# Attention order and page loading in a hybrid decoder layer: prompt first, all cache pages on SyncE

## The chip, the cores and the metric

The kernel runs on one core of one Trainium2 chip. The metric is device time in microseconds (us) of one execution of the whole program. A core has TensorE (PE, matmuls), VectorE (DVE), ScalarE (ACT), GpSimd (POOL) and SyncE (SP), each with its own instruction stream that runs in program order, and 16 DMA engines that move data between HBM and the on-chip memory SBUF. A stream waits on semaphores that other engines or finished transfers raise. SP, ACT and POOL issue transfers; each has a queue of its own.

## The reference

One decoder layer for 256 prompt rows and 64 sample rows (8 sequences of 8 tokens, each with 2048 cached tokens in 16 pages of 128). From the one projection `u = x @ w_in` three groups are computed side by side: a causal convolution, sparse attention, and retention. Then come the output projection, a norm and a mixture of 32 experts.

```python
kv_p = [prompt's own new rows];  kv_s = concat(cache[page_table], new rows)
cmp   = mean over blocks of 64 tokens of (cmp_k, cmp_v)          # compressed branch
p_cmp = softmax(q . k_cmp - slope * distance);  o_cmp = p_cmp . v_cmp
sel   = top-16 blocks by p_cmp summed over the head group        # selected branch
o_sel = softmax(q . k_sel - slope * distance) . v_sel
o_win = softmax(q . k_win - slope * distance) . v_win            # last 512 tokens
o     = g0 * o_cmp + g1 * o_sel + g2 * o_win
```

The prompt's attention needs nothing from the cache. The samples' attention needs, of every sequence, the 16 pages' compressed half (for the block means), the 16 pages' selected half, and a window of 512 rows.

## The kernel before

**Loads of the cache.** A page is two transfers of 128 KB: part 0 (the compressed keys and values) and part 1 (the selected ones). `page_loads` (lines 385 to 393) is a hardware loop of 4 rounds; each round reads 4 page numbers from SBUF into registers (line 388) and issues 4 transfers (line 391). SP runs `cmp_load(b)` for the 8 sequences into a buffer of two places, `cmp_slot[b % 2]`; from `b = 2` on it first waits until the means of sequence `b - 2` are done (`batch_means`). POOL meanwhile runs `sel_load(b)` and `window_load(b)` for b = 0 to 3 (lines 1950 to 1954). When all means are done, SP loads the selected pages of sequences 4 and 5 into the place of `cmp_slot`, and, after the first pair's output, those of 6 and 7. A window is one transfer of 512 KB. ACT's queue carries the weight tiles of the projection (23 of 512 KB, four ahead of TensorE).

**Order of the work.** TensorE projects 23 tiles (`proj`), turns some of them into rows (`rowsA` to `rowsD`), and then needs VectorE. VectorE, in its program order, sums the compressed pages of sequences 0 to 5 as they land (`cache_means`, lines 1333 to 1339), multiplies the convolution's gate (`conv_ready`), sums sequences 6 and 7, takes the rows, makes the prompt's block means (`pmean_ready`), the wide query matrix and the gates (lines 1357 to 1382). Then come the samples' attention for four pairs of sequences (`sw`, `sc`, `imp`, `vc`, `pt`, `o` are its PSUM jobs: scores, compressed scores, importance, values, turned weights, output), then the prompt's attention (`pcv`, `pc`, `ps`, `pct`, `ppt`, `po`), then retention, the output projection and the experts. POOL computes the convolution (240 steps, lines 1958 to 1966) once `conv_ready` and the rows `rowsC` of the third row tile are there, and then stores several outputs.

**Names the steps need.** PSUM has 8 banks; `jobs()` numbers every use, `full` waits until a bank holds its job, `freed` until it has been read, `close` ends one. `win`, `PT` (samples) and `Sp`, `PTp`, `pcT`, `vcp` (prompt) share the same SBUF bytes, from `X0` on. The last prompt job is `("po", 1, 3)`, the last sample job `("o", 3)`. The prompt's tables of distances are part of the constants `late`, which SP loads after `("o", 2)`.

Of the kernel before, what the change touches and what calls it, by code (L numbers as in the profile page):

```python
# [110 lines left out]
def jobs():  # L111
# [4 lines left out]
    out += [("sw", 0, c) for c in range(6)] + [("sc", 0), ("imp", 0), ("vc", 0)]  # L116
    for p in range(4):
        out += [("pt", p, q) for q in range(6)]
        if p < 3:
            out += [("sw", p + 1, c) for c in range(6)] + [("sc", p + 1)]  # L120
        out += [("o", p)]
        if p < 3:
            out += [("imp", p + 1), ("vc", p + 1)]
    out += [("pcv",)] + [("pc", qi, g) for qi in range(2) for g in range(2)]
    out += [("ps", 0, 0), ("ps", 0, 4)] + [("pct", qi, g) for qi in range(2) for g in range(2)]
    for n in range(9):
        if n < 7:
            out += [("ps", (n + 1) // 4, (n + 1) % 4), ("ps", (n + 1) // 4, (n + 1) % 4 + 4)]
        if n >= 1:
            out += [("po", (n - 1) // 4, (n - 1) % 4)]  # L130
        if n < 8:
            out += [("ppt", n // 4, n % 4), ("ppt", n // 4, n % 4 + 4)]
    for c in range(3):
# [12 lines left out]
def build(nc, A, O):  # L146
# [11 lines left out]
    with ctx:  # L158
# [116 lines left out]
        conv_t = Cut(C0 - NPR, C0).take(NPR)  # L275
        assert ru.at <= C0 - NPR and su.at <= C0 - NPR
# [39 lines left out]
        const_in, late_in, x_in, ids_in = sem("const_in"), sem("late_in"), sem("x_in"), sem("ids_in")  # L316
# [88 lines left out]
        def _(sp):  # L405
# [36 lines left out]
            full(sp, ("po", 1, 3))  # L442
# [92 lines left out]
        def _(pe):  # L535
# [38 lines left out]

            pe.wait_ge(qbd_ready, 1)
# [82 lines left out]

            job = ("pcv",)
            open_bank(pe, job)  # L660
            pe.wait_ge(pmean_ready, 1)
            close(turn(ps(job)[0:4, 0:128], cmp_p[:, 1]), job)

            def prompt_scores(qi, hh):
                i, g = hh % 4, hh // 4
                gp = slice(g * 64, g * 64 + 64)
                Kq = 128 * (qi + 1)
                job = ("ps", qi, hh)
                open_bank(pe, job)
                q = uT[gp, TQ + i, qi * 128:qi * 128 + 128]  # L670
                mm(ps(job)[:, 0:Kq], q, uT[gp, TSK, 0:Kq], True, True)
                close(mm(ps(job)[:, 256:256 + Kq], q, uT[gp, TWK, 0:Kq], True, True), job)


            for qi in range(2):
                for g in range(2):
                    job = ("pc", qi, g)
                    open_bank(pe, job)
                    gp = slice(g * 64, g * 64 + 64)
                    for i in range(4):  # L680
                        last = mm(ps(job)[:, 4 * i:4 * i + 4], uT[gp, TQ + i, qi * 128:qi * 128 + 128], cmp_p[gp, 0], True, True)
                    close(last, job)
            prompt_scores(0, 0)
            prompt_scores(0, 4)
            pe.wait_ge(pc_ready, 1)
            for qi in range(2):
                for g in range(2):
                    job = ("pct", qi, g)
                    open_bank(pe, job)
                    for k in range(4):  # L690
                        last = turn(ps(job)[0:4, k * 128:k * 128 + 128], pcs[:, 8 * qi + 4 * g + k])
                    close(last, job)

            def prompt_turn(n):
                qi, i = n // 4, n % 4
                for g in range(2):
                    m = 2 * n + g
                    job = ("ppt", qi, i + 4 * g)
                    open_bank(pe, job)
                    pe.wait_ge(p_scaled, m + 1)  # L700
                    for b2 in range(2):
                        for k in range(qi + 1):
                            c = (b2 * (qi + 1) + k) * 128
                            last = turn(ps(job)[:, c:c + 128], Sp[:, m % 4, b2, k * 128:k * 128 + 128])
                    close(last, job)

            def prompt_output(n):
                qi, i = n // 4, n % 4
                job = ("po", qi, i)
                open_bank(pe, job)  # L710
                for g in range(2):
                    m = 2 * n + g
                    gp = slice(g * 64, g * 64 + 64)
                    freed(pe, ("ppt", qi, i + 4 * g))
                    out = ps(job)[gp, 0:128]
                    mm(out, vcp[0:4, gp], pcT[0:4, 8 * qi + i + 4 * g], True, False)
                    for b2 in range(2):
                        for k in range(qi + 1):
                            last = mm(out, kvR[:, k, 3 + 2 * b2, gp], PTp[:, m % 4, b2 * (qi + 1) + k], False,
                                      b2 == 1 and k == qi)  # L720
                close(last, job)

            freed(pe, ("pcv",))
            for qi in range(2):
                for g in range(2):
                    freed(pe, ("pct", qi, g))
            for n in range(9):
                if n < 7:
                    prompt_scores((n + 1) // 4, (n + 1) % 4)
                    prompt_scores((n + 1) // 4, (n + 1) % 4 + 4)  # L730
                if n >= 1:
                    prompt_output(n - 1)
                if n < 8:
                    prompt_turn(n)
# [294 lines left out]
        def _(act):  # L1029
# [48 lines left out]
            def exp_s(p, n):  # L1078

                a, b = ((0, 576), (576, 2688))[n]  # L1080
                act.wait_ge(s_max, 2 * p + n + 1)
                SE.activation(S[:, a:b], S[:, a:b], ACT.Exp, bias=nmx[:, n + 1:n + 2],
                              accum_out=sums[:, n + 1:n + 2]).then_inc(s_exp, 1)

            def scale_s(p, n):
                a, b = ((0, 576), (576, 2688))[n]
                act.wait_ge(s_fac, 2 * p + n + 1)
                SE.activation(S[:, a:b], S[:, a:b], ACT.Copy, scale=fac[:, n + 1:n + 2]).then_inc(s_scaled, 1)  # L1088

            for p in range(4):  # L1090
                exp_s(p, 0)
                act.wait_ge(cmp_max, p + 1)
                SE.activation(st, st, ACT.Exp, bias=nmx[:, 0:1], accum_out=sums[:, 0:1]).then_inc(cmp_exp, 1)
                scale_s(p, 0)
                exp_s(p, 1)
                scale_s(p, 1)
                if p:
                    full(act, ("o", p - 1))
                take(("vc", p), (vcr[0:32], ps(("vc", p))[0:32, 0:256].rearrange("p (a b) -> p a b", a=2)))
                for q in (0, 2, 4):  # L1100
                    take(("pt", p, q), (PT[:, 4 * q:4 * q + 4], ps(("pt", p, q)).rearrange("p (a b) -> p a b", a=4)))

            full(act, ("o", 3))
# [31 lines left out]
            full(act, ("po", 1, 3))  # L1135
# [165 lines left out]
        def _(dve):  # L1301
# [81 lines left out]

            def add_bias(p):
# [86 lines left out]
            def prompt_scores(n):  # L1471
                qi, hh = n // 8, (n % 8) // 2 + 4 * (n % 2)
                Kq = 128 * (qi + 1)
                job = ("ps", qi, hh)
                full(dve, job)
                dist = const("distp")[:, 0:128] if qi == 0 else const("distp")[:, 128:384]
                if n >= 4:
                    m = n - 4
                    full(dve, ("ppt", m // 8, (m % 8) // 2 + 4 * (m % 2)))
                VE.scalar_tensor_tensor(out=Sp[:, n % 4, :, 0:Kq], in0=dist.unsqueeze(1).to_broadcast([128, 2, Kq]),  # L1480
                                        scalar=NSLOPE[hh], in1=ps(job).rearrange("p (a b) -> p a b", a=2)[:, :, 0:Kq],
                                        op0=MUL, op1=ADD).then_inc(bank_free[bank(job)], 1)
                freed(dve, job)
                seen(VE.tensor_reduce(mxp[:, n % 4], Sp[:, n % 4, :, 0:Kq], AX, MAXOP))
                VE.tensor_scalar(nmxp[:, n % 4], mxp[:, n % 4], -1.0, None, MUL).then_inc(p_max, 2)

            def prompt_factor(n):
                qi, hh = n // 8, (n % 8) // 2 + 4 * (n % 2)
                dve.wait_ge(p_exp, 2 * n + 2)
                f = facp[:, n % 4]  # L1490
                seen(VE.tensor_scalar(f, sump[:, n % 4], TINY, None, MAXOP))
                seen(VE.reciprocal(f, f))
# [631 lines left out]
```

## Time and profile before

| what | value |
|---|---|
| median of 3 runs (lowest to highest) | 1679.96 us (1672.06 to 1681.13) |
| the profiled execution | 1679.47 us |
| its span in the trace | 1677.8 us (1.7 us lie around it) |
| TensorE / VectorE / ScalarE / GpSimd busy | 1441.0 / 1240.8 / 939.0 / 297.0 us |
| data moved by DMA | 498.54 MB, mean 297 GB/s |

Times in the rows are counted from the start of the span. Roughly, the projection and the loads of the cache take the first 156 us, the samples' attention goes from 156 to 280, the prompt's attention from 281 to 344, retention and the output projection to about 431, and the experts take the rest. An instruction that only issues a transfer is not counted as busy, so SP shows no busy time; its timeline has the issues.

### The profile page before, as it was taken

Reading aid. Unit: us, or ns where it says so; the run is one execution under the profiler, and the core shown is the slowest. Engines: PE = TensorE matmul, PEld = TensorE weight load, DVE = VectorE, ACT = ScalarE, POOL = GpSimd, SP = SyncE. Lnnn points to the kernel's source line nnn. Section 1 sums busy time; section 2 is a strip of 40 time slices with the busy share of each in tenths; the row PEclk is TensorE's granted clock in tenths of the full one; section 3 lists DMA queues with packets and bytes.
Section 4 is the critical chain, followed back from the end, with each engine's and each line's share of the span. In section 5 each row is a group of like instructions: output and inputs, shape, how many; then the busy total and the mean of one; then the engine's idle time right before and its main releaser. Section 6 shows DMA issues by size and latency. Waiting matters only on the chain.

```text
span 1677.8 us, 22266 instructions
## 1 busy us (share of the span) xinstructions
PE 1441.0 (86%) x6497; PEld 1036.9 (62%) x6498; DVE 1240.8 (74%) x1279; ACT 939.0 (56%) x864; POOL 297.0 (18%) x416
## 2 busy tenths in 40 slices
PE   5993687889988999999999999999999999999850
PEld 3761476554536666666776676666777767767630
DVE  0246562855548999999789999999978897898835
ACT  0111322612116877887578778878756776787622
POOL 5303989800300001000000110001000001000000
PEclk8996795769898999999999999999999999999975
DMA  9974254132418999999989999999978999799734
GB/s 352 363 248 145 90 196 168 23 125 83 159 45 316 389 401 396 389 407 400 352 301 395 401 401 386 399 396 400 396 280 324 381 404 367 270 405 402 280 117 134
DMA packets 124956, 498.54 MB, mean 297 GB/s; under 512 B 21105, under 2 KB 46274, under 8 KB 91026
## 3 DMA queue, kind: packets, MB, share of 16 engines
q1 hardware_dynamic: 104146, 454.56, 70.6%
q0 software_dynamic: 14768, 29.16, 5.1%
q10 hardware_dynamic: 5984, 14.11, 2.4%
q8 instruction: 29, 0.48, 0.1%
q14 instruction: 29, 0.24, 0.0%
HBM read 499.43 MB, written 26.25 MB: 313 GB/s over the span
## 4 chain that ended last, share of the span: by engine, by line
PE 44%; DVE 24%; issue 14%; ACT 7%; SPq 6%; DMA 2%; DVEq 1%; ACTq 0%; POOL 0%; POOLq 0%
PE psum L537 42%; DVE w_lo L1790 14%; SPq L391 5%; ACT w_hi L1244 4%; ACT arena L1204 2%; PE psum L540 2%; DMA early<-in_pages 1%; DMA arena<-y_dram 1%; DVE arena L1814 1%; DVE x_split L1850 1%; DVE y_part L1856 1%; DVE arena L1434 1%; DVE arena L1435 1%; DVE arena L1336 1%; SPq L388 1%
## 5 line engine op out<-in xcount | busy, mean ns | idle before, releaser
L1790 DVE TENSOR_TENSOR w_lo<-arena,w_hi 128x2048 fp32r<-128x2048 f32 x352 | 795.4, 2288 | 106.4 <-ACT w_hi L1244 105.4
L1244 ACT ACTIVATE w_hi<-arena 128x2048 fp32r<-128x2048 f32 x344 | 652.9, 1914 | 251.3 <-PE psum L537 248.9
L537 PE MATMUL psum<-arena 128*128 128x64 f32 (+8 forms) x2514 | 518.7, 380 | 48.0 <-DMA arena<-in_w_in 17.6
L537 PEld LDWEIGHTS psum<-arena 128*128 128x128 f32 (+3 forms) x2514 | 354.3, 204 | 215.7 <-issue 162.4
L537 PE MATMUL psum<-w_lo,x_split 128*128 128x512 f32 x1408 | 401.9, 407 | 59.6 <-DVE w_lo L1790 54.0
L537 PE MATMUL psum<-w_hi,x_split 128*128 128x512 f32 x1628 | 441.3, 399 | 9.0 <-DVE x_split L1850 5.9
L537 PEld LDWEIGHTS psum<-w_lo,x_split 128*128 128x128 f32 x1408 | 255.2, 190 | 173.0 <-DVE w_lo L1790 126.3
L537 PEld LDWEIGHTS psum<-w_hi,x_split 128*128 128x128 f32 x1628 | 306.2, 191 | 73.2 <-issue 6.1
L2009 POOL DMA_INDIRECT y_dram<-y_part,arena x32 | 39.0, 1218 | 1016.8 <-DVE y_part L1856 732.0
L540 PE MATMUL psum<-arena 128*128 128x128 f32 (+4 forms) x501 | 80.3, 313 | 66.3 <-ACT arena L1088 30.2
L1336 DVE TENSOR_REDUCE arena<-early 128x32 f32<-128x2048 f32 x16 | 35.8, 2280 | 109.0 <-DMA early<-in_pages 109.0
L540 PEld LDWEIGHTS psum<-arena 128*128 128x128 f32 (+4 forms) x501 | 66.2, 158 | 80.9 <-issue 38.2
L1965 POOL TENSOR_SCALAR arena<-arena,conv_w 128x256 f32<-128x256 f32 (+1 forms) x120 | 82.5, 687 | 11.8
L1966 POOL TENSOR_TENSOR arena<-arena 128x256 f32<-128x256 f32 (+1 forms) x120 | 68.9, 574 | 10.0
L1204 ACT ACTIVATE arena<-psum 128x512 f32<-128x512 f32 x128 | 66.0, 602 | 5.0 <-PE psum L537 3.9
L537 PE MATMUL psum<-early,arena 128*128 128x512 f32 (+1 forms) x152 | 65.9, 637 | 0.0
L1056 ACT ACTIVATE arena<-psum 128x320 f32<-128x320 f32 x23 | 10.0, 437 | 90.6 <-PE psum L537 90.6
L2003 POOL DMA_INDIRECT arena<-h_dram,arena x32 | 42.2, 1318 | 69.2 <-PE psum L540 55.3
L1307 DVE COPY arena<-psum 128x128 f32<-128x128 f32 (+5 forms) x62 | 26.3, 436 | 34.8 <-PE psum L540 21.5
L1040 ACT ACTIVATE arena<-psum 128x512 f32<-128x512 f32 (+6 forms) x32 | 15.9, 517 | 59.2 <-PE psum L540 59.0
L537 PEld LDWEIGHTS psum<-early,arena 128*128 128x128 f32 (+1 forms) x152 | 25.0, 179 | 37.9 <-issue 37.7
L1856 DVE TENSOR_TENSOR y_part<-psum,y_part 64x1024 f32<-64x1024 f32 x27 | 32.6, 1208 | 13.6 <-ACT y_part L1219 13.6
(231 smaller groups left out, 750.2 us busy)
## 6 DMA issues: line engine op xcount, KB each, us to landing
arena<-in_w_up SPq DMA_DIRECT2D x256, 1024.0 KB, 7.6
arena<-in_w_down SPq DMA_DIRECT2D x128, 1024.0 KB, 7.3
early<-in_pages SPq DMA_DIRECT2D x160, 128.0 KB, 2.9
arena<-in_w_in ACTq DMA_DIRECT2D x23, 512.0 KB, 7.2
arena<-in_pages POOLq DMA_DIRECT2D x32, 128.0 KB, 7.3
early<-in_pages POOLq DMA_DIRECT2D x32, 128.0 KB, 6.6
arena<-in_pages SPq DMA_DIRECT2D x32, 128.0 KB, 2.2
early<-in_w_plg SPq DMA_DIRECT2D x1, 4096.0 KB, 15.1
```

Of the source, the lines that this page charges most:

```text
L391: eng.dma_start(dst[:, bass.ds(k * 1024 + n * 256, 256)], A["pages"][bass.ds(page, 1), :, part * 256:part * 256 + 256].rearrange("a p n -> ...
L537: return TE.matmul(out, lhsT, rhs, start=start, stop=stop, skip_group_check=True)
L540: return TE.transpose(out, in_, ident[0:in_.shape[0], 0:in_.shape[0]])
L1204: SE.activation(hu[0:CAP, n * 512:n * 512 + 512], psum[0:CAP, n, :], ACT.Copy).then_inc(hu_ready, 1)
L1244: SE.activation(w_hi[:, (8 + t) % 3], chunk_in[(8 + t) % 6], ACT.Copy).then_inc(hi_ready, 1)
L1336: last = VE.tensor_reduce(cm[:, b, kind].rearrange("p (a b) -> p a b", b=2), cmp_slot[:, b % 2, :, kind].rearrange("p a (b s) -> p a b s", ...
L1790: VE.tensor_tensor(w_lo[:, at], chunk_in[buf], w_hi[:, at].bitcast(f32), SUB).then_inc(lo_ready, 1)
L1856: VE.tensor_tensor(y_rows[0:HALF].rearrange("p (c n) -> p c n", c=2), psum[0:HALF, 4:6, :], y_low.rearrange("p (c n) -> p c n", c=2), ADD) ...
L1965: seen(GE.tensor_scalar(tmp, src(t), conv_w[:, k, t:t + 1], None, MUL))
L1966: seen(GE.tensor_tensor(dst, dst, tmp, ADD))
L2003: pool.indirect_dma_start(out=xg, out_offset=None, in_=h_dram, in_offset=bass.IndirectOffsetOnAxis(ap=slots[:, i, 0:1].bitcast(u32), axis= ...
L2009: pool.indirect_dma_start(out=y_dram, out_offset=bass.IndirectOffsetOnAxis(ap=slots[:, i, 1:2].bitcast(u32), axis=0), in_=y_rows, in_offse ...
```

## The change

The prompt's attention is put in front of the samples' attention in the streams of TensorE, ScalarE and VectorE and in `jobs()`. POOL loads nothing from the cache any more. SP loads all of it: the compressed pages of sequences 0 and 1; then for b = 2 to 7 the compressed pages of b, each followed, up to b = 5, by the selected pages of b - 2; then the prompt's distance tables into a place of their own (`dists`, over tiles that the convolution's gate has used); and after the means, as before, the selected pages of 4 and 5. The windows of sequences 0 to 3 are loaded after the last prompt job `("po", 1, 3)`, since the prompt's buffers lie in their place. VectorE waits for `dist_in` ahead of the prompt's attention and for `late_in` ahead of retention. ScalarE's and SP's waits that stood between the stages move with them. The order of `cache_means` and of what follows it on VectorE up to the gates is unchanged.

```diff
@@ SP
-            for b in range(NB):
+            cmp_load(0)
+            cmp_load(1)
+            for b in range(2, NB):
                 cmp_load(b)
+                if b < 6:
+                    sel_load(page_loads, b - 2)
+            sp.wait_ge(conv_ready, 1)
+            sp.dma_start(dists, A["late"][:, 0:LAY["distp"][1] + LAY["distcmp"][1]]).then_inc(dist_in, 16)
             sp.wait_ge(batch_means, NB)
             sel_load(page_loads, 4)
             sel_load(page_loads, 5)
+            full(sp, ("po", 1, 3))
+            for b in range(4):
+                window_load(sp, b)
             full(sp, ("o", 0))
             window_load(sp, 4)
...
             full(sp, ("o", 3))
             sp.dma_start(w_out, A["w_out"]).then_inc(wout_in, 16)
-            full(sp, ("po", 1, 3))
             sp.dma_start(pT, A["pT"]).then_inc(pT_in, 16)
@@ POOL
-            pool.wait_ge(ids_in, 16)
-            pool.wait_ge(x_in, 16)
-            page_loads = page_loader(pool)
-            for b in range(4):
-                sel_load(page_loads, b)
-                if b == 3:
-                    full(pool, ("proj", NTILE - 1))
-                window_load(pool, b)
             pool.wait_ge(conv_in, 48)
             pool.wait_ge(conv_ready, 1)
             full(pool, ("rowsC", 2))
@@ TensorE, ScalarE, VectorE and jobs(): the prompt's block moves, whole, ahead of the samples' block
@@ VectorE
-            dve.wait_ge(late_in, 16)
+            dve.wait_ge(dist_in, 16)
             for qi in range(2):
                 for g in range(2):
                     job = ("pc", qi, g)
...
+            dve.wait_ge(late_in, 16)
             for m in range(3):
                 freed(dve, ("rowsD", m))
@@ ScalarE
-            full(act, ("po", 1, 3))
             freed(act, ("rowsC", 2))
```

## Rows read from the trace of the kernel before

**Rows 1.** Who waited for whom, 0 to 160 us: total us, times, longest

```profile
DVE arena L1336 <- DMA early<-in_pages: 109.0, 8, 48.7
```

**Rows 2.** Timeline of VectorE: start, length, instruction, count, [idle before <- releaser]

```profile
144.29 4.48 DVE L1336 TENSOR_REDUCE arena<-early 128x32 f32<-128x2048 f32 x2 [7.48 <-DMA early<-in_pages]
148.81 0.20 DVE L1339 TENSOR_SCALAR arena<-arena 128x64 f32<-128x64 f32 x1
...
156.53 0.47 DVE L1381 TENSOR_REDUCE arena<-arena 128x3 f32<-128x24 f32 x4
```

**Rows 3.** Timeline of SP, page issues: start, length of the stretch, count

```profile
10.06 53.29 SPq L391 DMA_DIRECT2D early<-in_pages  x32
...
61.52 81.11 SPq L391 DMA_DIRECT2D early<-in_pages  x97
...
149.91 24.23 SPq L391 DMA_DIRECT2D early<-in_pages  x32
...
200.31 25.73 SPq L391 DMA_DIRECT2D arena<-in_pages  x32
```

**Rows 4.** What SP's queue waited for, 8 to 180 us; page issues, min/median/max ns

```profile
SPq L387 <- DVE arena L1339: 7.2, 2, 6.2
...
L391 SPq DMA_DIRECT2D early<-in_pages x160: 342/343/6932, 10.1 to 173.8; - x160
```

**Rows 5.** Busy time by stretch; last: TensorE clock (1.00 is 2.4 GHz), DMA share, GB/s

```profile
10.00:60.00 50.00, 40.23 (x139) 27.64 (x138) 4.67 (x3) 4.68 (x9) 31.34 (x60) 0.90 1.05 368
...
150.00:170.00 20.00, 12.31 (x61) 6.88 (x59) 17.18 (x47) 4.39 (x10) 15.82 (x19) 0.67 0.56 161
...
260.00:280.00 20.00, 19.27 (x100) 18.52 (x99) 1.43 (x4) 1.20 (x2) 18.00 (x23) 0.59 0.00 1
```

**Rows 6.** Timeline of POOL: its last pages, the convolution's first and last step

```profile
62.10 2.47 POOL L391 DMA_DIRECT2D early<-in_pages  x4 [1.00 <-issue]
...
152.55 0.55 POOL L1963 TENSOR_SCALAR arena<-arena,conv_w 128x256 f32<-128x256 f32 x1 [30.47 <-PE psum L540]
...
327.60 0.32 POOL L1966 TENSOR_TENSOR arena<-arena 128x64 f32<-128x64 f32 x1
```

**Rows 7.** DMA issues: transfer, queue, count, KB each, median us from issue to landing

```profile
arena<-in_w_out SPq DMA_DIRECT2D x1, 4096.0 KB, 12.2
...
out_win_s<-in_cache_win POOLq DMA_DIRECT2D x1, 4032.0 KB, 27.3
...
arena<-in_early SPq DMA_DIRECT2D x1, 1384.0 KB, 10.1
...
slot_dram<-in_empty SPq DMA_DIRECT2D x1, 768.0 KB, 11.7
...
arena<-in_pT SPq DMA_DIRECT2D x1, 320.0 KB, 14.6
```

**Rows 8.** Timeline of VectorE at the start of the prompt's attention

```profile
280.48 0.46 DVE L1466 COPY arena<-psum 64x64 f32<-64x64 f32 x2 [17.45 <-PE psum L537]
...
285.06 0.36 DVE L1501 SCALAR_TENSOR_TENSOR arena<-early,psum 128x4 f32<-128x4 f32 x4 [0.52 <-PE psum L537]
```

**Rows 9.** Timeline of TensorE around the two attentions

```profile
156.26 6.71 PE L537 MATMUL psum<-arena 128*64 128x512 f32 x32 [1.70 <-DVE arena L1371]
...
187.64 10.89 PE L537 MATMUL psum<-arena 128*64 128x32 f32 x94
...
263.18 17.20 PE L537 MATMUL psum<-arena 32*128 32x64 f32 x88 [0.73 <-DVE arena L1307]
...
344.38 0.72 PE L537 MATMUL psum<-arena 64*128 64x128 f32 x8
...
373.72 13.07 PE L537 MATMUL psum<-early,arena 128*128 128x512 f32 x24
```

**Rows 10.** Window loads issued by SP: issue min/median/max ns, landing

```profile
L401 SPq DMA_DIRECT2D arena<-in_windows x4: 359/390/421, 198.6 to 226.7; - x4
...
DMA to landing us min/median/max: 3.5/4.2/4.9
```

More of the change, by code:

```diff
@@ L132, in jobs @@
             out += [("ppt", n // 4, n % 4), ("ppt", n // 4, n % 4 + 4)]
+    out += [("sw", 0, c) for c in range(6)] + [("sc", 0), ("imp", 0), ("vc", 0)]
+    for p in range(4):
+        out += [("pt", p, q) for q in range(6)]
+        if p < 3:
+            out += [("sw", p + 1, c) for c in range(6)] + [("sc", p + 1)]
+        out += [("o", p)]
+        if p < 3:
+            out += [("imp", p + 1), ("vc", p + 1)]
     for c in range(3):
@@ new lines, in _ @@
+            for qi in range(2):
+                for g in range(2):
+                    job = ("pc", qi, g)
+                    open_bank(pe, job)
+                    gp = slice(g * 64, g * 64 + 64)
+                    for i in range(4):
+                        last = mm(ps(job)[:, 4 * i:4 * i + 4], uT[gp, TQ + i, qi * 128:qi * 128 + 128], cmp_p[gp, 0], True, True)
+                    close(last, job)
+            prompt_scores(0, 0)
+            prompt_scores(0, 4)
+            pe.wait_ge(pc_ready, 1)
@@ new lines, in prompt_output @@
+            def prompt_output(n):
+                qi, i = n // 4, n % 4
+                job = ("po", qi, i)
+                open_bank(pe, job)
+                for g in range(2):
+                    m = 2 * n + g
+                    gp = slice(g * 64, g * 64 + 64)
+                    freed(pe, ("ppt", qi, i + 4 * g))
+                    out = ps(job)[gp, 0:128]
+                    mm(out, vcp[0:4, gp], pcT[0:4, 8 * qi + i + 4 * g], True, False)
+                    for b2 in range(2):
+                        for k in range(qi + 1):
+                            last = mm(out, kvR[:, k, 3 + 2 * b2, gp], PTp[:, m % 4, b2 * (qi + 1) + k], False,
+                                      b2 == 1 and k == qi)
+                close(last, job)
@@ L675, in _ @@
[L675 to L734, printed above, removed]
             def head(hh):
@@ L1076, in _ @@
             act.dma_start(Vnew[64:128], kvR[0:64, 2, 3]).then_inc(vnew_in, 16)
[L1078 to L1103, printed above, removed]
             take(("pcv",), (vcp[0:4], ps(("pcv",))[0:4, 0:128]))
@@ new lines, in prompt_factor @@
+            def prompt_factor(n):
+                qi, hh = n // 8, (n % 8) // 2 + 4 * (n % 2)
+                dve.wait_ge(p_exp, 2 * n + 2)
+                f = facp[:, n % 4]
+                seen(VE.tensor_scalar(f, sump[:, n % 4], TINY, None, MAXOP))
+                seen(VE.reciprocal(f, f))
+                VE.tensor_tensor(f, f, gsig[:, qi, 3 * hh + 1:3 * hh + 3], MUL).then_inc(p_fac, 1)
+            dve.wait_ge(dist_in, 16)
+            for qi in range(2):
+                for g in range(2):
+                    job = ("pc", qi, g)
+                    full(dve, job)
+                    for i in range(4):
+                        last = VE.scalar_tensor_tensor(out=pcs[:, 8 * qi + 4 * g + i], in0=distcmp[:, qi], scalar=NSLOPE[4 * g + i],
+                                                       in1=ps(job)[:, 4 * i:4 * i + 4], op0=MUL, op1=ADD)
+                    last.then_inc(bank_free[bank(job)], 1)
@@ L1468, in _ @@
                 last.then_inc(bank_free[bank(("o", p))], 1)
[L1471 to L1492, printed above, removed]
-                VE.tensor_tensor(f, f, gsig[:, qi, 3 * hh + 1:3 * hh + 3], MUL).then_inc(p_fac, 1)
-            dve.wait_ge(late_in, 16)
-            for qi in range(2):
-                for g in range(2):
-                    job = ("pc", qi, g)
-                    full(dve, job)
-                    for i in range(4):
-                        last = VE.scalar_tensor_tensor(out=pcs[:, 8 * qi + 4 * g + i], in0=const("distcmp", 2, 4)[:, qi], scalar=NSLOPE[4 * g + i],
-                                                       in1=ps(job)[:, 4 * i:4 * i + 4], op0=MUL, op1=ADD)
-                    last.then_inc(bank_free[bank(job)], 1)
```

168 lines of the change are left out of this document (115 added, 53 removed).

## The prediction

> **What bounds the kernel now.** I read the list of waits first, then the timelines of the engines that it names, backwards from the start of the attention. Up to 160 us VectorE idles 109.0 us in 8 waits for compressed pages [rows 1], and POOL 30.5 us for rows that VectorE has not yet let go [rows 6]. So the first stage ends when the last sequence's pages have landed. VectorE sums sequence 7 from 144.29 on, is done at 149.01, and 8.0 us later, at 157.00, it has rows, queries and gates ready [rows 2]. What makes those pages late is SP. Its 128 compressed transfers run from 10.06 to 142.63 (61.52 + 81.11) [rows 3]; the last one lands 1.66 us later.
>
> Three prices are to be seen in that stretch. The first 32 pages take 53.3 us (1.67 each) while the DMA engines are full (share 1.05, 368 GB/s); the other 96 take 142.63 - 63.35 = 79.3, less 7.2 of waits for VectorE, so 0.75 each [rows 3 to 5]. The 32 pages after 149.91, when neither POOL nor ACT loads anything of size, take 24.23: 0.757 each, at a share of 0.56 and 161 GB/s [rows 3, 5]. So a page costs SP 0.76 us with half the DMA time unused: it is paced by the issuing stream, of which the issue instruction alone is 0.343 us [rows 4] and reading the page numbers and looping the rest. POOL issued its 64 pages beside that, up to 64.6 [rows 6].
>
> From 156.26 on the two attentions follow each other with no wait for a transfer worth naming: samples 156.26 to 280.38 on TensorE (124.1 us), prompt from VectorE's last sample copy at 280.94 to 344.38 (63.4 us) [rows 8, 9].
>
> **The change part by part.** *The reorder itself.* VectorE runs in order, and all eight `cache_means` stay ahead of both attentions. The prompt's attention, which needs no page, therefore still starts only after the last compressed page. It takes the place of the samples', it doesn't fill the wait. Its gain is nothing by itself.
>
> *64 page transfers move from POOL to SP, in front of the last compressed page.* In the new SP order the compressed pages of sequence 7 are the twelfth of twelve groups: 192 transfers instead of 128. At 0.757 that is 145.3 us. The waits for the means (7.2 us before) go under the selected pages, which are issued between. What is left is the stall of the full DMA engines at the start, 29.1 us over the first 32 pages (53.3 - 24.2) [rows 3]. From both sides: none of it stays, or all of it. POOL's 64 pages and three windows were 10 MB, and the 50 us from 10 to 60 moved 18.4 MB (50 x 368) [rows 5]; without them, and with 66 pages of SP (8.7 MB) where there were 31 (4.1), demand falls by 5.4 MB to about 70% of that. So most of the stall goes. What stays is SP's own start: the constants and the empty list, 2.2 MB, lie ahead of the pages in its queue [rows 7], 6 us at 368 GB/s. I take 6. Last issue: 10.06 + 145.3 + 6 = 161.4; landed 163.0; summed (4.72 as before) at 167.8 instead of 149.0: **+18.8 us**. By the lowest price (0.75, no stall) the means end at 160.5, +11.5; with the whole stall at 190.9, +41.9; with 0.804 a page (the last group of [rows 3]) and 6 us of stall at 176.8, +27.8.
>
> For 128 KB the row shows that the issue is what a page costs: 0.757 us at a DMA share of 0.56 [rows 3, 5]. The Trainium skill ("DMA: Bandwidth & Descriptors", section "Issuing engines are not separate DMA queues") holds that issuing from several engines at once saves only the sequencer's issue time, and that this is usually small beside the transfer. The trace doesn't agree with the second half for this size; by the rule the 64 moved pages would add next to nothing, and this term would be 0.
>
> *Start of the prompt.* In the old place VectorE reached the compressed scores 4.48 us (280.94 to 285.42) ahead of being through with them, most of that waiting for TensorE [rows 8]. In the new place TensorE can run these while VectorE still makes queries and gates, about 2.5 us early. I take **-2.0**; ends -3 and 0. The distance tables are issued right after the last page, some 10 us ahead of their use: nothing; if late, the landing of a small transfer, 2 to 3 us as for the pages.
>
> *Windows behind the last prompt job: the new wait.* SP waits for `("po", 1, 3)`, then issues windows 0 to 3, 0.36 to 0.42 us each. The first sample matmul waits for sequences 0 and 1. SP's windows landed 3.5 to 4.9 us after issue [rows 10]. Second one: 0.1 + 0.4 + 4.9 = 5.4, plus 0.1 to start. Nothing hides it: TensorE's next instruction in order is that matmul, VectorE's is its bias, ScalarE's its exponent; VectorE's last prompt copies (0.7 us) lie inside. **+5.5**; ends 4.0 and 9 (four windows sharing the queue). On SP, nothing that anyone needs is queued behind this wait: the selected pages of 4 and 5 are issued after the means and take 24 us of the prompt's 62.
>
> *Removed from POOL.* Its pages ended at 64.6 and then it stood until 152.55 [rows 6]; the convolution starts when VectorE lets the rows go. It moves with the means, +18.8, and ends at 346.7 (327.9 + 18.8), while its first reader, after the last attention, comes at about 366: nothing. If that cover went, the convolution would decide; it would have to slip by another 19 us.
>
> *Loads moved past `("o", 3)`.* `w_out` (12.2 us) had 64 us of prompt attention to hide in, and now has only retention, with `pT` behind it in the queue [rows 7]. TensorE first needs `pT` 29.3 us after the last attention (373.72 - 344.38) [rows 9]. One after the other they take 12.2 to 26.8 us (14.6 for `pT`, though that one stood beside a cache copy of 27.3 us [rows 7] that POOL issues right after the convolution and that now lies a few us earlier against the stage). Nothing, with some 2.5 us of cover at the worst; if gone, a few us.
>
> *Clock.* TensorE idles, in front of the first attention as before, and a few us more in front of the samples. The last output ran 88 matmuls in 17.20 us at a clock of 0.59, between the two levels of 1.2 and 2.4 GHz, where an earlier stretch took 10.89 for 94 [rows 5, 9]. I take zero; ends -7 (the last output at the high level, and the first scores a little faster) and +6 (one more output at the low one).
>
> **Sum.** +18.8 - 2.0 + 5.5 = +22.3. Against the profiled execution's own 1679.47 (the median of the runs is 0.5 higher): **1702 us**. By the same steps the prompt's attention ends at 237 (157.0 + 18.8 + 63.4 - 2.0), the samples' starts at 242.7 and retention at 366.7.
>
> **The rivals.** *Bytes, not issues, are what SP's pages cost.* SP's pages speed up once POOL's are gone, the same bytes are moved in the same time, and the means end at 149 as before. Then only -2.0 + 5.5 is left: +3.5, 1683, no slower than can be told. For it: the 1.67 us a page under full engines. Against: 0.75 with the projection's tiles beside it and 0.757 with nothing. It decides the sign of what can be told from a price of 0.71 us a page downwards in the new order ((10.06 + 192 x 0.71 + 6.4 = 152.8) with no stall, +7); nothing in the trace is that cheap. 0.11. (The rule of the Trainium skill's page "DMA: Bandwidth & Descriptors" that is weighed above would give this case.)
>
> *The stall stays.* The queue is as clogged at the start as before because ACT's tiles and SP's own constants fill it, and the first 32 pages still take 53 us. Then 1679.5 + 41.9 + 3.5 = 1725. For it: single issues were held up to 6.9 us [rows 4] by a queue in which those constants stood first. Against: the byte count above. 0.13.
>
> *The change does not load what it says.* In its words the compressed pages come first. If the order were that, the means would end at 10.06 + 128 x 0.757 + 6 + 6.4 = 119.4, 29.6 early, and the time would be 1653. But the loop puts four groups of selected pages between. 0.02.
>
> **How the numbers follow.** My forecast (one queue of 192 issues, most of the stall gone) has 0.74. Its own ends: +11.5 - 3 + 4.0 - 7 = +5.5 (1685) and +27.8 + 9 + 6 = +43 (1722), which need all bounds at once. The range 1683 to 1720 takes in the byte rival and leaves out the full stall, the other order and a little at the upper end, under 2 in 10. A run of this kernel can tell about 0.5%, 8.4 us, from no change. Slower: forecast but for its low tail (0.71) and the full stall (0.13), 0.84. Within: the byte rival and that tail, 0.14. Faster: 0.02.
>
> **What would show it.** In the changed kernel's trace: SP's 192 page issues end near 161, at 0.75 to 0.80 each after the start; VectorE's last `cache_means` ends near 168; the prompt's compressed scores follow within some 8 us and its last output comes near 237; TensorE then stands about 5.5 us for a window; retention starts near 367; the experts' stretch keeps its length. If the page price falls below 0.71, or the means end near 150, I am wrong by the first term. If the means end near 168 and the time is still not longer, a stage behind them has become faster, and the clock of the samples' attention is the place to look.

## The result, and the profile after

The changed kernel takes **1699.63 us** (median of 4 runs, 1699.18 to 1706.48); the kernel before took 1679.31 beside it. The ratio is 1.0151, with a 95% interval of 1.0108 to 1.0194: slower by 1.5%, or 20 us. The profiled execution of after took 1706.48 us (span 1704.7), 27.0 more than the profiled one of before. The 7 us between this execution and its three neighbours have a place of their own, shown at the end of this section.

First the cause as SP's timeline shows it: start, length of the stretch, count. The line of the page issues is now L393, that of the windows L403; the changed order is to be read in the alternation of `early` (compressed, and later the selected pages of sequences 4 and 5) and `arena` (selected pages of 0 to 3).

```profile
10.24 36.94 SPq L393 DMA_DIRECT2D early<-in_pages  x48
48.23 12.60 SPq L393 DMA_DIRECT2D arena<-in_pages  x16
62.02 12.31 SPq L393 DMA_DIRECT2D early<-in_pages  x16
75.40 11.46 SPq L393 DMA_DIRECT2D arena<-in_pages  x16
87.93 74.69 SPq L393 DMA_DIRECT2D early<-in_pages  x96
162.83 0.36 SPq L430 DMA_DIRECT2D arena<-in_late  x1
...
170.06 25.07 SPq L393 DMA_DIRECT2D early<-in_pages  x32
```

The 192 issues (the stretch of 96 holds two more selected groups) end at 162.62, where the 128 of before ended at 142.63 [rows 3]. That is (162.62 - 10.24) / 192 = 0.794 us a page, and the first 48 take no more than 0.77 each: there is no stall at the start, where before 32 pages took 53.29 us [rows 3]. Up to 163 us SP waits for no means: its only such wait, 6.0 us, lies behind the last of the 192 issues.

VectorE's timeline (start, length, [idle before <- releaser]) answers to [rows 2]: the last two sums of compressed pages, the gates, and the last of the prompt's compressed scores, which now follow.

```profile
164.46 4.48 DVE L1345 TENSOR_REDUCE arena<-early 128x32 f32<-128x2048 f32 x2 [7.66 <-DMA early<-in_pages]
168.97 0.19 DVE L1348 TENSOR_SCALAR arena<-arena 128x64 f32<-128x64 f32 x1
...
176.69 0.46 DVE L1390 TENSOR_REDUCE arena<-arena 128x3 f32<-128x24 f32 x4
...
180.11 0.36 DVE L1423 SCALAR_TENSOR_TENSOR arena<-arena,psum 128x4 f32<-128x4 f32 x4 [0.52 <-PE psum L547]
```

The means end at 169.16, 20.15 us later than before. VectorE's wait for compressed pages, from the list of waits up to 185 us (total, times, longest), has grown from 109.0 [rows 1] by 20.3:

```profile
DVE arena L1345 <- DMA early<-in_pages: 129.3, 8, 27.3
```

So the prompt's attention did not fill the wait for pages; it starts behind a longer one. Then TensorE's timeline, which answers to [rows 9]: the last prompt output, the first sample scores, the last sample output, the matmuls that read `pT`, and the first ones of the output projection.

```profile
237.81 1.09 PE L547 MATMUL psum<-arena,early_rows 128*64 128x128 f32 x8
242.70 8.40 PE L547 MATMUL psum<-arena 128*64 128x512 f32 x32 [3.80 <-DMA arena<-in_windows]
...
349.97 20.73 PE L547 MATMUL psum<-arena 32*128 32x64 f32 x96 [0.73 <-DVE arena L1316]
...
400.60 13.26 PE L547 MATMUL psum<-early,arena 128*128 128x512 f32 x24
415.49 27.70 PE L547 MATMUL psum<-arena 128*128 128x512 f32 x64 [0.22 <-DVE arena L1316]
```

The second line has the new wait, 3.80 us for windows. The last matmul group began at 388.62 in before, so the whole +26.87 has built up by 415.49, and the experts behind it keep their length. By stages of these two executions: means +20.15, from gates to the prompt's end -1.7 (61.75 after the gates, against 63.44 after VectorE's last sample copy), window +3.8, samples +2.7 (126.8 against 124.1), retention up to the output projection +1.75 (45.99 against 44.24): +26.7. The last term goes with TensorE's clock: retention's first matmuls, from 369.6 to 375.7, ran at a granted clock of 0.50, and those of before, from 344.4 to 348.3, at 1.00.

**A term that comes and goes.** A second profile of the unchanged after (1698.68 us) has the same page chain, 0.15 us off, but its samples' attention is 9.55 us shorter. One matmul group makes 9.15 us of that difference, the last sample output. From the first profile, and then from the second, a window of busy times (stretch, PE, PEld, DVE, ACT, POOL with counts; then TensorE's clock, where 1.00 is 2.4 GHz, DMA share, GB/s), and for the second the timeline line too:

```profile
350.00:369.00 19.00, 19.00 (x87) 18.65 (x87) 0.00 (x0) 0.75 (x1) 10.12 (x17) 0.50 0.68 148
```

```profile
351.77 11.08 PE L547 MATMUL psum<-arena 32*128 32x64 f32 x96 [0.77 <-DVE arena L1316]
...
351.00:363.00 12.00, 11.08 (x97) 10.65 (x96) 1.25 (x6) 2.47 (x4) 9.50 (x17) 1.00 0.74 147
```

The same 96 matmuls take 20.73 us at the low level (0.50) and 11.08 at the high one. The last output itself is the first 88 of them; the other 8 open retention, which doesn't follow it in before. The 88 alone take 19.57 and 10.42 us, and 17.20 in before, which began them at the high level and ended them at the low one (0.71 from 263 to 270, 0.50 from 270 on; the mean of 260 to 280 is 0.59) [rows 5, 9]. Of the profiles of the ten runs below, two show the 88 at the high level (10.42), six at the low one (19.57) and two between (17.8). The times of one kernel spread by some 10 us (before 1672 to 1681, the second set of after 1695 to 1705), as much as this term; in the sets below before spreads further, 1664 to 1681, so it can't be the only one. The fastest executions of before also have the highest mean clock (0.921 at 1663.98 us, 0.911 at 1681.05); which stage gave it is not shown without a trace.

### The profile page after: what moved, and what is told of

Read it like the earlier page. It is cut to its first block, busy times and chain, and to the rows that moved or that the text cites. A ratio compares the mean times of both kernels' runs of the same rounds, so it can differ in the third digit from the quotient of the medians.

```text
span 1704.7 us, 22262 instructions
## 1 busy us (share of the span) xinstructions
PE 1446.9 (85%) x6497; PEld 1043.3 (61%) x6498; DVE 1241.6 (73%) x1279; ACT 939.2 (55%) x864; POOL 260.8 (15%) x347
## 4 chain that ended last, share of the span: by engine, by line
PE 45%; DVE 22%; issue 15%; ACT 7%; SPq 7%; DMA 2%; DVEq 1%; ACTq 0%; POOL 0%; POOLq 0%
PE psum L547 43%; DVE w_lo L1800 13%; SPq L393 5%; ACT w_hi L1253 4%; PE psum L550 2%; ACT arena L1213 2%; SPq L390 1%; DMA arena<-y_dram 1%; DVE arena L1824 1%; DVE x_split L1860 1%; DVE y_part L1866 1%; DVE arena L1509 1%; DVE arena L1510 1%; ACT arena L1123 1%; ACT arena L1129 0%
## 5 line engine op out<-in xcount | busy, mean ns | idle before, releaser
L547 PE MATMUL psum<-arena 128*128 128x64 f32 (+9 forms) x2514 | 522.9, 383 | 38.7 <-DMA arena<-in_w_in 8.0
L547 PEld LDWEIGHTS psum<-arena 128*128 128x128 f32 (+4 forms) x2514 | 359.7, 206 | 205.4 <-issue 161.1
L550 PEld LDWEIGHTS psum<-arena 128*128 128x128 f32 (+4 forms) x501 | 66.8, 159 | 111.7 <-DVE early_rows L1316 56.0
L1967 POOL TENSOR_SCALAR arena<-arena,conv_w 128x256 f32<-128x256 f32 (+1 forms) x120 | 86.7, 722 | 11.8
L1123 ACT ACTIVATE arena<-arena 128x576 f32<-128x576 f32 (+1 forms) x8 | 11.3, 1416 | 59.7 <-DVE arena L1511 35.8
```

The costliest lines, as they stand in the source:

```text
L547: return TE.matmul(out, lhsT, rhs, start=start, stop=stop, skip_group_check=True)
L550: return TE.transpose(out, in_, ident[0:in_.shape[0], 0:in_.shape[0]])
L1967: seen(GE.tensor_scalar(tmp, src(t), conv_w[:, k, t:t + 1], None, MUL))
```

## Experiments

All were timed beside the kernel before on the same chip. Ratios are to before, with 95% intervals.

### Is it the pages on SP, or the new order of the attentions?

Two kernels undo one half each. The first keeps prompt first, windows behind the prompt and the distance tables, but POOL issues the selected pages of sequences 0 to 3 again:

```diff
-            cmp_load(0)
-            cmp_load(1)
-            for b in range(2, NB):
+            for b in range(NB):
                 cmp_load(b)
-                if b < 6:
-                    sel_load(page_loads, b - 2)
@@ POOL, ahead of the convolution
+            page_loads = page_loader(pool)
+            for b in range(4):
+                sel_load(page_loads, b)
```

> The changed kernel with one part undone: POOL issues the selected pages of sequences 0 to 3 again (no windows), SP only the compressed ones in front of the means. Theory (the 64 moved page issues make the means late): last means end near 149 as in the kernel before, prompt's attention 157 to 219, window wait 3.8 us, time 1683 to 1686, slower than before by 3 to 7 us only. Rival (the reorder itself costs: the window wait, a lower clock in the attentions): means near 149 too, but the time stays near 1700.

Measured: 1674.74 us (1670.61 to 1682.41), ratio 0.9998 (0.997 to 1.0027). Its time is that of before. SP's timeline and the last sums:

```profile
10.04 127.43 SPq L394 DMA_DIRECT2D early<-in_pages  x128
...
139.81 4.48 DVE L1344 TENSOR_REDUCE arena<-early 128x32 f32<-128x2048 f32 x2 [8.18 <-DMA early<-in_pages]
...
219.63 7.97 PE L544 MATMUL psum<-arena 128*64 128x512 f32 x32 [3.73 <-DMA arena<-in_windows]
```

The means end at 144.51, 4.5 us earlier than before (three early windows are gone from POOL's queue, which may be why; no run separates it), and the window wait of 3.73 us is there. The loss of after is not. Expected were 1683 to 1686, and it came out some 10 us lower: 4.5 us are the earlier means, which were not counted, and 2.4 that before itself stood at 1677.07 in this set; the other 3 lie within the spread of this kernel's executions. The same run shows where the stall at the start came from. Up to 63 us, with POOL's pages beside them, SP issued 39 pages in 54.49 us, in after 48 in 36.94:

```profile
10.04 54.49 SPq L394 DMA_DIRECT2D early<-in_pages  x39
```

The second is the kernel before with nothing but the new loading order on SP (windows behind the projection, where POOL had the last of them):

```diff
-            for b in range(NB):
+            cmp_load(0)
+            cmp_load(1)
+            for b in range(2, NB):
                 cmp_load(b)
+                if b < 6:
+                    sel_load(page_loads, b - 2)
+            full(sp, ("proj", NTILE - 1))
+            for b in range(4):
+                window_load(sp, b)
@@ POOL: its page and window loads are taken out
```

> The kernel before with the other part done alone: samples' attention first as before, but SP issues all pages in the new order (windows 0 to 3 right behind the last compressed group, on SP). Theory: means end near 169, no window wait, time 1698 to 1700. Rival (the reorder costs, the loads are hidden): near 1680.

Measured: 1698.16 us (1688.56 to 1698.77), ratio 1.0123 (1.0053 to 1.0193).

```profile
87.47 75.47 SPq L391 DMA_DIRECT2D early<-in_pages  x96
...
164.75 4.48 DVE L1343 TENSOR_REDUCE arena<-early 128x32 f32<-128x2048 f32 x2 [7.93 <-DMA early<-in_pages]
```

The chain is that of after to 0.3 us, and the time lies 1.5 to 3.6 us below the two medians of after, with no window wait in this kernel. The two together: the pages on SP are the loss, and the reorder, apart from the window wait that it brings, is worth nothing that can be told.

### How does the time follow the number of groups ahead of the last compressed page?

Four selected groups stand there in after. Zero and two, with the rest as it is (the remaining groups follow the distance tables):

```diff
-            cmp_load(0)
-            cmp_load(1)
-            for b in range(2, NB):
+            for b in range(NB):
                 cmp_load(b)
-                if b < 6:
-                    sel_load(page_loads, b - 2)
             sp.wait_ge(conv_ready, 1)
             sp.dma_start(dists, ...)
+            for b in range(4):
+                sel_load(page_loads, b)
```

> The changed kernel with SP's order changed: all eight compressed groups, then the distance tables, then the selected pages of 0 to 3. Theory: 128 issues instead of 192 in front of the last means; they end near 107, and the sums of sequences 6 and 7 then wait behind the convolution's gate for the projection's end (near 112), so the means end near 124 and the time is 1655 to 1660, faster than the kernel before. Rival (the reorder costs): the time stays above 1690. Rival (bytes pace the pages, not issues): the pages cost less than 0.70 us each.

Measured: 1656.86 us (1654.42 to 1657.24), ratio 0.989 (0.9827 to 0.9952).

```profile
9.98 101.98 SPq L393 DMA_DIRECT2D early<-in_pages  x128
...
112.51 0.69 DVE L1357 TENSOR_TENSOR arena<-arena 128x512 f32<-128x512 f32 x1 [17.19 <-ACT arena L1070]
...
113.39 4.47 DVE L1343 TENSOR_REDUCE arena<-early 128x32 f32<-128x2048 f32 x2
...
118.00 4.47 DVE L1343 TENSOR_REDUCE arena<-early 128x32 f32<-128x2048 f32 x2
```

Issues end at 111.96 (0.797 a page). The last two sums have no idle time in front: VectorE was held before them by the convolution's gate (L1357), which waited 17.19 us for ScalarE, and the means end at 122.7.

```diff
-                if b < 6:
+                if b < 4:
                     sel_load(page_loads, b - 2)
@@ behind the distance tables
+            sel_load(page_loads, 2)
+            sel_load(page_loads, 3)
```

> The changed kernel with two groups of selected pages (sequences 0 and 1) between the compressed ones instead of four; those of 2 and 3 follow the distance tables. Theory (0.76 us for each issue in front of the last means): 32 issues fewer, means 24 us earlier (near 145), time 1675 to 1678. Rival (the time follows bytes or the reorder): within 5 us of 1700.

Measured: 1676.78 us (1667.79 to 1682.15), ratio 0.9991 (0.9959 to 1.0023).

```profile
138.40 4.48 DVE L1347 TENSOR_REDUCE arena<-early 128x32 f32<-128x2048 f32 x2 [7.61 <-DMA early<-in_pages]
```

Means end at 143.1, 26 us earlier than in after, for 32 issues of 0.8 us. With four, two and zero groups the time is 1700, 1677 and 1657: each group of 16 pages ahead of the last compressed one costs 10 to 12 us. The means move by 46.5 us over the four groups, the time by 43 to 45, so nearly all of it reaches the end.

As the yardstick for the first three of these runs, after unchanged beside them:

> The changed kernel unchanged, for a second profile beside the one that lies 7 us above the other executions. Theory: the page chain (means near 169) and the window wait (3.8 us) are the same; what differs is the clock of TensorE in the samples' attention and in retention, 2.7 and 1.7 us longer than before in the first profile; time 1699 to 1701. Rival: the page chain itself varies by some us from execution to execution.

Measured: 1701.79 us (1695.46 to 1705.29), ratio 1.0163 (1.0093 to 1.0234). Its profile is the second one shown above. The page chain is the same, as expected. The samples' attention is 6.8 us shorter than in before instead of 2.7 longer, but retention keeps its excess: it takes 45.7 us, 1.5 more than in before, again with a low clock at its start (0.65 from 362.2 to 368.1).

### Issue or bytes?

The rival that bytes pace the pages has two tests. The first has the same bytes in more issues: each of the 64 selected pages as two transfers of 64 partitions.

```diff
-                        eng.dma_start(dst[:, bass.ds(k * 1024 + n * 256, 256)],
+                        for c in range(cuts):
+                            rows = slice(c * 128 // cuts, (c + 1) * 128 // cuts)
+                            eng.dma_start(dst[rows, bass.ds(k * 1024 + n * 256, 256)],
```

> The changed kernel with each selected page of sequences 0 to 3 issued as two transfers of 64 partitions: the same bytes in rows of the same size, 64 more issues in front of the last means. Theory (the issuing stream paces the pages): 0.45 to 0.57 us for each more, means 29 to 36 us later, time 1728 to 1736. Rival (bytes pace them): 1700.

Measured: 1752.94 us (1749.46 to 1758.61), ratio 1.0471 (1.0401 to 1.054). Far above what bytes would give, and above what I expected of issues too. SP's timeline of one group, then the durations of its issues (min/median/max ns, first and last start):

```profile
48.09 27.51 SPq L395 DMA_DIRECT2D arena<-in_pages  x32
...
L395 SPq DMA_DIRECT2D arena<-in_pages x96: 342/492/1657, 48.1 to 370.0; - x96
```

A group took 12.60 us in 16 whole transfers and takes 27.51 in 32 halves, each half issued in 0.49 us at the median, where a whole one takes 0.342. The last compressed issue ends at 218.22 instead of 162.62: 55.6 / 64 = 0.87 us per added issue, for no added byte. I had expected 0.45 to 0.57, taking the issue at 0.343.

The second has the same issues and bytes, with a shorter stream of instructions around them: the page loops written out, with constant addresses in place of the loop's registers.

```diff
-                with eng.Fori(0, NPG // 4) as k:
-                    eng.load(regs, page_ids[0:1, bass.ds(k * 4 + b * NPG, 4)])
+                for k in range(NPG // 4):
+                    eng.load(regs, page_ids[0:1, k * 4 + b * NPG:k * 4 + b * NPG + 4])
...
-                        eng.dma_start(dst[:, bass.ds(k * 1024 + n * 256, 256)],
+                        eng.dma_start(dst[:, k * 1024 + n * 256:k * 1024 + n * 256 + 256],
```

> The changed kernel with the page loops written out: the same 192 issues in the same order, without the loop's branch and counter (about 0.39 us for each round of four) and with fixed destinations (about 0.06 us for each page). Theory (SP's instruction stream paces the pages): 0.62 to 0.68 us a page instead of 0.76, means 15 to 25 us earlier, time 1676 to 1686. Rival (the transfers' queue paces them and the stream only waits for it): price and time as in the changed kernel, near 1700.

Measured: 1680.93 us (1673.74 to 1683.82), ratio 1.0032 (1.0009 to 1.0055).

```profile
75.55 61.99 SPq L393 DMA_DIRECT2D early<-in_pages  x96
...
139.93 4.48 DVE L1345 TENSOR_REDUCE arena<-early 128x32 f32<-128x2048 f32 x2 [6.05 <-DMA early<-in_pages]
```

0.646 us a page where after has 0.778 in the same stretch, and means at 144.6. The DMA engines were not what held the pages back: the same transfers go faster when SP has fewer instructions between them. SP's own records in before say the same. Between two rounds of four, from 151.97 to 153.07, it runs the loop's counter and branch, reads four page numbers (0.30 us) and works on them in registers (0.17 us), with no gap over 0.12 us. Written out, the new placement is level with before to 0.3%.

### What the window wait is worth

The prompt's score and transpose buffers move off the places of windows 0 and 1, so that these can be loaded right after the selected pages of 4 and 5.

```diff
+            window_load(sp, 0)
+            window_load(sp, 1)
             full(sp, ("po", 1, 3))
-            for b in range(4):
+            for b in range(2, 4):
                 window_load(sp, b)
```

> The changed kernel with the prompt's buffers moved away from the place of windows 0 and 1, which SP loads before the prompt's attention ends; windows 2 and 3 stay behind it. Theory: the 3.8 us wait of TensorE for a window goes and nothing takes its place but the last prompt copies on VectorE (0.7 us): 3 to 4 us faster than the changed kernel, 1696. Rival: another wait takes its place, time near 1700.

Measured: 1695.52 us (1692.91 to 1700.36), ratio 1.0121 (1.0059 to 1.0184), some 4 to 6 us below after, though the intervals overlap. The timeline is sharper: the matmuls that follow the first sample scores, in this kernel and then in after:

```profile
247.33 0.40 PE L551 MATMUL psum<-arena 128*128 128x32 f32 x2 [2.78 <-DVE arena L1496]
```

```profile
253.82 0.38 PE L547 MATMUL psum<-arena 128*128 128x32 f32 x2 [2.73 <-DVE arena L1492]
```

They start 7.4 us after the last prompt output here and 14.9 in after. 3.8 of that is the wait itself; the scores behind it also take 8.40 us in after and about 5.2 here, where nothing idles ahead of them. Two things are seen there in after. TensorE's weight load waits for the second window too (from the list of waits: total us, times, longest):

```profile
PEld psum L547 <- DMA arena<-in_windows: 0.9, 1, 0.9
```

And TensorE, which had idled for the first window, was granted a clock of 0.50 from 242.7 to 247.0 and 1.00 only from 249.0 on; here it was 1.00 from 239.3 to 244.6. Over the whole stretch from the gates to the last sample output the two differ by 5.5 us (192.4 against 186.9), with the last output at the low level in both.

### A version that beats both

Compressed pages first, windows 0 and 1 early, and the convolution's gate moved behind the last two `cache_means` on VectorE, where the run with zero groups had shown it in the way:

```diff
+            for b in range(6, NB):
+                cache_means(b)
             dve.wait_ge(conv_e, 1)
...
             last.then_inc(conv_ready, 1)
-            for b in range(6, NB):
-                cache_means(b)
```

> A combined version: compressed pages first, windows 0 and 1 without the wait, and the convolution's gate on VectorE behind the last means instead of between sequences 5 and 6. Theory: means end near 115, the projection ends near 111, so the rows start near 117; against the kernel before 32 us less for the means, 1 less at the prompt's start, nothing for windows: 1645 to 1650. Rival (the projection or the pages' landing takes over): above 1655.

Measured: 1647.73 us (1643.79 to 1649.57), ratio 0.9838 (0.9776 to 0.99): in the expected range, with means at 118.9, 4 us later than expected.

```profile
9.83 102.55 SPq L395 DMA_DIRECT2D early<-in_pages  x128
...
114.22 4.48 DVE L1347 TENSOR_REDUCE arena<-early 128x32 f32<-128x2048 f32 x2 [7.55 <-DMA early<-in_pages]
```

And the same with the page loops written out:

> The combined version (compressed pages first, windows 0 and 1 without the wait, the convolution's gate behind the means) with the page loops written out. Theory: the compressed issues end near 102 instead of 112, the projection and the gate (near 114) then set the start of the rows instead of the means (118.9): 3 to 5 us faster than the combined version, 1643 to 1645. Rival: the projection slows or the means stay where they are, 1648.

Measured: 1643.67 us (1642.91 to 1645.74), ratio 0.9805 (0.9771 to 0.9839).

```profile
9.92 85.64 SPq L395 DMA_DIRECT2D early<-in_pages  x128
...
99.93 4.48 DVE L1347 TENSOR_REDUCE arena<-early 128x32 f32<-128x2048 f32 x2 [4.21 <-DMA early<-in_pages]
...
112.66 0.69 DVE L1363 TENSOR_TENSOR arena<-arena 128x512 f32<-128x512 f32 x1 [8.03 <-ACT arena L1074]
```

The means end at 104.6, 14 us before those of the other version, yet the gates end only 6.1 us earlier (121.76 against 127.86): now VectorE waits 8.03 us for ScalarE, which still works on the projection. The medians differ by 4 us, with ranges that overlap. Pages no longer bound the stage.

## Why the prediction was right, point by point

**The bound.** It was the chain of compressed pages on SP, as read. With four groups, two and none ahead of the last of them, the time moves with the means, and with the same four groups on POOL the loss is gone.

**Page price and stall.** Their sum was right, 161.4 forecast and 162.62 measured for the last issue; both terms were not. The price taken, 0.757 a page, divides a stretch of 32 issues by its count [rows 3], but the stretch ends with its last issue and leaves out the pause behind the last round of four, in which SP reads the next page numbers. That pause is to be seen between two stretches of the first timeline above: 75.40 + 11.46 = 86.86, and the next begins at 87.93, 1.07 us later. With it the price is (24.23 + 1.07) / 32 = 0.791, and 192 pages take 192 x 0.791 - 1.07 = 150.8 us, 5.5 more than I had. Measured are 152.4, so of the 6 us of stall no more than 1.6 came. The two errors nearly cancel, so the sum was right by luck.

The lower bound of 0.75 was misread as well. It takes 7.2 us of waits for VectorE off the 79.3 us of 96 pages, but 6.2 of these 7.2 [rows 4] stand between 142.63 and 149.91, behind the last compressed page. Only 0.9 lies inside, which leaves 0.82 a page. So no row of before had a compressed page at 0.75, and little was there to go under the selected pages.

That most of the stall would go was right, its reason only in part. I had put the demand from 10 to 60 us at 70% of before; in after the DMA engines are still full then, at 327 GB/s, 89% of the 368 of before [rows 5]. The other loads did not stay as they were: TensorE gets its weight tiles from ACT's queue sooner, runs 181 matmuls of the projection in that stretch instead of 139, and ends the projection 11.4 us earlier. The stretch, and then the projection's end in before and in after:

```profile
10.00:60.00 50.00, 50.00 (x181) 35.04 (x181) 14.03 (x9) 6.09 (x12) 0.00 (x0) 1.00 1.00 327
```

```profile
89.59 31.66 PE L537 MATMUL psum<-arena 128*128 128x320 f32 x117
```

```profile
89.79 20.08 PE L547 MATMUL psum<-arena 128*128 128x320 f32 x74
```

At this share of 1.00 SP's issues were not held up (the longest up to 63 us took 1.02 us); at 1.05 with POOL's pages beside it they were (6.93 us), in before and in the run that gave POOL its pages back (39 pages by 63 us). Whether it is the bytes of those pages or the second queue as such that holds SP isn't settled.

**The rival of bytes.** Refuted twice: more issues for the same bytes cost 0.87 us each, and the same bytes with fewer instructions go at 0.646 a page, a price under the 0.71 from which that rival would have decided, but reached by SP's program and not by the absence of POOL. The Trainium skill ("DMA: Bandwidth & Descriptors", section "Issuing engines are not separate DMA queues") calls the issue time that several engines save usually small beside the transfer; here it was 20 us of means for 64 transfers of 128 KB, so the trace disagrees for this size.

**The rival of the stall.** It gave 1725. It failed because it gave the stall to ACT's tiles and SP's constants, which are still there.

**The other order.** Priced at 1653 without being the change; run, it took 1656.86, with means at 122.7 instead of 119.4. The 3.3 us are the convolution's gate in front of the last means.

**Start of the prompt.** Taken as -2.0; VectorE is through with the compressed scores 3.3 us after the gates, against 4.5 before: -1.2. The prompt's whole stretch is 1.7 us shorter in this execution, in the second profile of after 0.7 longer.

**The window wait.** Taken as 5.5, seen as 3.80 us of idle time, under the lower bound of 4.0. The sum let the first matmul wait for the second window. It waits for the first alone, which landed at 242.56, 3.6 us after its issue; the second landed at 243.85, 4.95 us after the prompt's end, and cost the 0.9 us seen above. The effect is 5.5 in the two profiles compared above, since the scores behind the wait run slower, at a lower clock: the number was right by luck, for a reason that I hadn't given.

**Cover of the moved work.** POOL's convolution moved to a later end, by 22 us, and still stands over 20 us ahead of TensorE's first transposes of its result at 373.80; its first and its last step:

```profile
172.71 0.55 POOL L1965 TENSOR_SCALAR arena<-arena,conv_w 128x256 f32<-128x256 f32 x1 [172.29 <-PE psum L550]
...
349.35 0.32 POOL L1968 TENSOR_TENSOR arena<-arena 128x64 f32<-128x64 f32 x1
```

The loads behind `("o", 3)` became slower than forecast but cost nothing. From the list of DMA issues (KB, median us to landing), against 12.2 and 14.6 before [rows 7]:

```profile
arena<-in_w_out SPq DMA_DIRECT2D x1, 4096.0 KB, 21.5
...
arena<-in_pT SPq DMA_DIRECT2D x1, 320.0 KB, 22.9
```

`pT` was issued at 369.95, landed at 392.9, and TensorE reads it at 400.60. In the second profile of after it landed 28.8 us after issue, at 391.4, and was read at 393.03: 1.6 us of cover, less than the 2.5 that I had called the worst case.

**Clock.** Zero was taken, with ends at -7 and +6. It is the term that moved most between executions: 9.15 us between the two levels of the last sample output. In the profiled execution it gave +2.4 against before (19.57 against 17.20), with 1.75 more in retention; in the second one -6.8, with 1.5 more in retention. So it lay within its ends in both, but not evenly about before. The measured change of the medians, 20.3 us, is under the 24.5 that the other terms come to below; which levels the executions without a trace had is not known, and that the median came within 2.4 us of 1702 is in part luck.

**The sum.** +18.8 - 2.0 + 5.5 against +20.15 - 1.2 + 5.5 (the wait with what follows it): 22.3 and 24.5, with the clock on top. Of the marks forecast for the profile, the last page issue (161) came at 162.62, the last means (168) at 169.16, the prompt's end (237) at 238.90 and retention's start (367) at 369.5.

## What to carry to other kernels

Here transfers of 128 KB whose addresses come from registers were paid for on SP, at the pace of its instruction stream (0.79 us each, 0.65 with the loop written out). So before moving such transfers to another engine, count the issues that will stand ahead of the one that the bound waits for, and multiply by the measured spacing from one start to the next, pauses included. Work that is put in front to fill a wait fills it only if no engine that runs in order still has the waiting instruction ahead of that work. And take the sum apart once more when it comes out right: here two terms were some 5 us off in opposite directions.

## What the hardware showed that I had not expected

- Half a page isn't half an issue: a transfer of 64 partitions took SP 0.49 us to issue (the median), a whole one of 128 partitions 0.342.
- 96 small matmuls with the same instructions ahead of them ran at 1.2 GHz in one execution and at 2.4 in the next of the same program (20.73 and 11.08 us), which is 0.6% of this kernel's time.
- With POOL's pages beside them SP issued 39 pages in 54.49 us, alone 48 in 36.94, though the DMA engines were full both times (365 and 327 GB/s).
